# Moving the inputs of the short matmuls, the tiles of the mixer and ten dot products in a three-layer transformer kernel

## The chip, the core and the metric

The kernel runs on one core of one Trainium2 chip. Its engines work side by side: TensorE (PE in the profile, with its weight loads as PEld) multiplies, VectorE (DVE) and ScalarE (ACT) do the arithmetic on vectors, GpSimd (POOL) does a little arithmetic and starts some transfers, SyncE (SP) starts the others. The metric is the time of one execution on the device in microseconds (us), the median of several runs.

## The reference

The sequence is 512 tokens of 1024 features in fp32. Three layers follow each other; every layer adds a mixer and a feed-forward part to the running value `x`.

```python
# layers 0 and 1 (first block); modulation from c: mod = silu(c) @ ada_w[i] + ada_b[i]
h = _modulate(_rmsnorm(x, norm_g[i, 0]), sh1, sc1)
y = _short_conv_mixer(...)  if i == 0 else  _rwkv7_mixer(...)     # i == 1: RWKV-7 scan over tokens
x = x + gt1 * y
h = _modulate(_rmsnorm(x, norm_g[i, 1]), sh2, sc2)
x = x + gt2 * (jnp.square(jax.nn.relu(h @ mlp_w1[i])) @ mlp_w2[i])
# second block
x = x + 0.5 * swiglu(rmsnorm(x, ffn1_norm), w_gate, w_up, w_down)
x = x + concat(retention, differential attention) @ w_out
x = x + memory_cross_attention(rmsnorm(x), rmsnorm(mem), wq, wkv, wo)   # kv = mem(256 tokens) @ wkv
x = x + 0.5 * swiglu(rmsnorm(x, ffn2_norm), w_gate, w_up, w_down)
return rmsnorm(x, final_norm)
```

## The kernel before

**Split products.** All large products are done in fp32r, and every fp32 operand is split in a high part and a low part. The weights come from HBM into the ring `raw`; ACT copies them into a slot of `WHs` (line 1405, the high part), DVE subtracts that from the raw value into a slot of `WLs` (line 2079, the low part). A product of one 128 by 128 block of weights is then three matmuls: high by high, high by low, low by high (lines 782, 786, 788 in `dense`; lines 833, 836, 838 in `fast`). The moving operand has 512 columns (all tokens) in most of them.

**Quads.** In nine products, the ones of kind "s" (`mw2_0a`, `mw2_0b`, `mw2_1a`, `mw2_1b`, `mw2_1c`, `f1d_a`, `f1d_b`, `f2d_a`, `f2d_b`), two blocks of outputs by two halves of the tokens are computed by seven products in place of eight, with 256 columns each. `fast` runs them: four pairs of output blocks, seven units in each pair (counted 0 to 27 through a stage below), five or six blocks of weights in a unit, three matmuls for each. That is 420 matmuls of 256 columns in a stage of depth five (six stages) and 504 in one of depth six (three stages), 4,032 in all. Their moving operand is the tile `HT` (`HT0` in layer 0), which holds the seven combinations of the hidden values. The combinations of weights (units 1, 2, 4 and 6 of a pair) are added by DVE in layer 0 (lines 2088 to 2102) and by accumulating transfers in most of the later stages. Results are drawn from PSUM into `X` by DVE (line 2166, `draw`), one draw for each unit; unit 2 of a pair waits for draw 0, unit 4 for draw 2, unit 5 for draw 1 and unit 6 for draw 4, because they share a PSUM bank (`BEFORE`).

**DVE's order.** Each engine's program is written out by hand and runs in that order. In `dense` of the DVE program, each unit u first does `ahead(u)` (the sums and low parts of weights up to unit u+2), then `after(u)`, if there is one, then the draws of unit u. In layer 0 `after` is `ada_step`: one dot product of 1024 elements on DVE (line 2117), which makes one column of the modulation vector from a tile `ada` that a POOL transfer brought. There are three such tiles, and POOL's next transfer waits for the dot three before it. The first 16 dots are in the start-up; 80 more are spread over layer 0, five of them in `mw2_0a` and five in `mw2_0b`, after units 10, 12, 17, 19 and 24.

**Where tiles lie.** The large tiles have fixed byte offsets in each partition. With RG as the start of the weight ring, `WHs` is at RG + 16384, `WLs` 12288 further, and the work area WK is at RG + 40960. `WHs` and `WLs` are thus 24576 and 12288 bytes below WK, and a block of 128 weights is 512 bytes long. In this text the **distance** of a moving tile is its offset above WK, modulo 512: it is how far its start lies from the start of a block of weights, modulo 512. Rows within a moving tile are multiples of 512 bytes long, so a tile has one distance throughout. `HH` and `HL` (normed inputs), `HM` and `OXH` have distance 0, `HT` has 64, the mixer's inputs `M0H`, `M0L`, `M1H`, `M1L` have 64, and `MNs` (the memory's normed features, moving operand of `wkv`, 256 columns, 384 matmuls) has 0. `LR`, `VY`, `KVA`, `T2` and the tiles `Md`, `Ma`, `Mg` of the mixer (plain fp32 products) have 64 too.

Of the kernel before, what the change touches and what calls it, by code (L numbers as in the profile page):

```python
# [6 lines left out]
F32R = mybir.dt.float32r  # L7
# [17 lines left out]
NADA = 3  # L25
# [480 lines left out]
def build(nc, D, out):  # L506
    ctx = ExitStack()
    with ctx:
# [39 lines left out]
        WK = RG + 40960  # L548

        def at_(name, off, shape, dt=F32):  # L550
            return nc.alloc_sbuf_tensor_at(name, shape, dt, offset=off)
# [8 lines left out]
        HH = at_("HH", WK, [128, 8, 512], F32R)  # L560
        HL = at_("HL", WK + 16384, [128, 8, 512], F32R)
        HID = at_("HID", WK + 32768, [128, 2, 10, 512], F32R)
        HT = at_("HT", WK + 32832, [128, 2, 6, 1792], F32R)
        wsum = at_("wsum", WK + 119040, [128, 768])
        HT0 = at_("HT0", WK + 32832, [128, 2, 5, 1792], F32R)
        wsum0 = at_("wsum0", WK + 104512, [128, 640])
        tmp_ = at_("tmp", WK + 122880, [128, 4, 512])
        cbc = at_("cbc", WK + 131072, [128, 1024])[:, :]
        ada = at_("ada", WK + 107072, [128, NADA, 1024])
        ada1 = at_("ada1", WK + 32768, [128, 16, 1024])  # L570
        HM = at_("HM", WK + 32768, [128, 2, 16, 512], F32R)
        cvt = at_("cvt", WK + 49152, [128, 2 * 528 + 2 * 512])

        HP = at_("HP", WK, [128, 8 * 513])
        MX = [[at_("M%d%s" % (i, n), WK + 16448 + 32768 * i + 16384 * j, [128, 8, 512], F32R) for j, n in enumerate("HL")]
              for i in range(2)]
        ML = [at_("M%df" % i, WK + 32832 + 32768 * i, [128, 8, 512]) for i in range(2)]
        MW = {n: at_("M" + n, WK + o, [128, 8, 512]) for n, o in (("d", 49216), ("a", 65600), ("g", 81984))}
        LR = at_("LR", WK + 16448, [128, 2, 8, 512])
        VY = at_("VY", WK + 49216, [128, 2, 8, 512])  # L580
        KVA = at_("KVA", WK + 81984, [128, 3, 8, 512])
        T64w = at_("T64w", WK + 131136, [128, 2, 512], F32R)
        T2 = at_("T2", WK + 131136, [128, 2, 512])
        T64a = at_("T64a", WK + 81984, [128, 2, 512], F32R)
        GHs = at_("GHs", WK + 4096, [128, 2, 2, 512], F32R)
        nb_ = at_("nb", RG, [128, 9728])

# [3 lines left out]
        atb = at_("atb", WK + 112640, [128, 2, 4, 512])  # L591
        Qx = at_("Qx", WK + 32768, [128, 8, 512])
        MEM = at_("MEM", WK + 73728, [128, 8, 256])
        MNs = at_("MNs", WK + 81920, [128, 2, 8, 256], F32R)
        KTm = at_("KTm", WK + 98304, [128, 8, 256])
        VFm = at_("VFm", WK + 106496, [128, 8, 256])
        MV = at_("MV", WK + 114688, [128, 2, 1024])
# [9 lines left out]
        one = eps6[:, 0:1]  # L607
# [61 lines left out]
        early, late = TOKENS  # L669
        xm = lambda i: (lambda k: (MX[i][0][:, k], MX[i][1][:, k]))  # L670

# [17 lines left out]
        def inputs(src):  # L689
            return HT0 if src[0:5] == "mw1_0" else HT  # L690

# [32 lines left out]
        def pe_program(pe, on):  # L724
# [86 lines left out]
            def fast(name, beside=None):  # L811
                src = name.replace("mw2", "mw1")
                HT = inputs(src)
                for a in range(BLOCKS[name] // 2):
# [4 lines left out]
                    for i in order:  # L819
# [8 lines left out]
                        for k in range(n):  # L828
                            if beside and (name, a) == END:
                                beside(i, k)  # L830
                            w = slice(128 * k, 128 * k + 128)
                            on.wait_ge(*S.at("ch", src, k, g))
                            pe.matmul(o[b], WHs[:, s, w], HT[:, 0, k, x], start=k == 0 and i not in before, stop=False,  # L833
                                      skip_group_check=i in before)
                            on.wait_ge(*S.at("cl", src, k, g))
                            pe.matmul(o[b], WHs[:, s, w], HT[:, 1, k, x], start=False, stop=False, skip_group_check=i in before)  # L836
                            on.wait_ge(*S.at("lo", u))
                            t = pe.matmul(o[b], WLs[:, s, w], HT[:, 0, k, x], start=False, stop=k == n - 1, skip_group_check=i in before)  # L838
                        t.then_inc(*S.up("mm_dense", ("full", name, a, i), ("used", u)))
# [538 lines left out]
        def act_program(act, on):  # L1378
# [240 lines left out]
            def mix_high(t):  # L1619
                i, f = MIXES[t // 8][1], t % 8  # L1620
                on.wait_ge(*S.at("mixb", t))
                act.activation(MX[i][0][:, f], ML[i][:, f], ACT.Copy).then_inc(*S.up("a_mix", ("xhi", t)))  # L1622

# [183 lines left out]
            for m in range(8):  # L1807
                if m in (2, 4):
                    ahead(FIRST["w_o"] - 2 + m // 2, len(WANT))
                on.wait_ge(*S.at("og", m))  # L1810
                act.activation(MX[0][0][:, m], YT[:, m], ACT.Copy).then_inc(*S.up("a_in", ("oghi", m)))
            dense("w_o", residual("w_o"))
# [252 lines left out]
        def dve_program(dve, on):  # L2065
# [38 lines left out]
            def dense(name, evac=None, after=None, part=slice(None)):  # L2104
                limit = HALT if FIRST[name] < HALT else len(WANT)
                for u, _, ended in list(steps(name))[part]:
                    ahead(u, limit)
                    if after:
                        after(u - FIRST[name])
                    for m in ended:  # L2110
                        if evac:
                            evac(m)
# [56 lines left out]
            def residual(name):  # L2169
                waiting = []  # L2170

                def evac(m):
                    of, to, tag = RESIDUAL[name]
                    if isinstance(m, tuple):
                        draw(name, *m)
                        for n, b in waiting:
                            close(name, n, b)
                        waiting[:] = closed(m)
                        if m == (BLOCKS[name] // 2 - 1, 6):
                            for n, b in waiting:  # L2180
                                close(name, n, b)
                        return
                    on.wait_ge(*S.at("full", name, m))
                    if of in ("x0", "back"):
                        on.wait_ge(*S.at("X", of, 7))
                    else:
                        on.wait_ge(*S.at("X", of, m))
                    if isinstance(GATE[name], tuple):
                        on.wait_ge(*S.at("mod", 6 * GATE[name][0] + GATE[name][1]))
                    dve.scalar_tensor_tensor(out=X[:, m], in0=taken(name, m), scalar=gate(name, m), in1=X[:, m], op0=MUL,  # L2190
                                             op1=ADD).then_inc(*S.up("v_evac", ("X", to, m), ("free", name, m)))
                    close(name, m, m)
                return evac
# [155 lines left out]
            def low(src, k, g, x):  # L2349
                on.wait_ge(*S.at("ch", src, k, g))  # L2350
                HT = inputs(src)
                dve.tensor_tensor(HT[:, 1, k, GROUP[g]], x, HT[:, 0, k, GROUP[g]].bitcast(F32), SUB).then_inc(*S.up("v_in", ("cl", src, k, g)))
# [44 lines left out]
            def last_lows(name):  # L2397
                m = BLOCKS[name] - 1
                T = staged(name)
                return low_last(name, m // 2, T[:, 0], T[:, 1], tmp_[:, m % 4])  # L2400

            def mlp(layer, after=None):
                tag = "m%d" % layer
                inverse(tag)
                coefficients(tag, layer, 3, "g%d1" % layer)
                shifted_by_norm(tag, 0)
                shifted(tag, layer, 3, 0)
                shifted_by_norm(tag, 1)
                shifted_by_norm(tag, 2)
                shifted(tag, layer, 3, 1)  # L2410

                def within(i):
                    if i < 5:
                        shifted_by_norm(tag, i + 3)
                    if i < 6:
                        shifted(tag, layer, 3, i + 2)
                    elif after:
                        after(i)
                    if i == 11:
                        on.wait_ge(*S.at("mod", 6 * layer + 5))  # L2420
                        dve.tensor_scalar(ngate[:, 8 * layer:8 * layer + 8], mod[:, 48 * layer + 40:48 * layer + 48], -1.0, None,
                                          MUL).then_inc(*S.up("v_mod", ("ngate", layer)))

                def before_last(name, step):
                    return (lambda i: step(i) if i < LAST[name] - FIRST[name] else None) if step else None

                for part in MLP[layer]:
                    one, two = "mw1_%d%s" % (layer, part), "mw2_%d%s" % (layer, part)
                    if KIND[two] == "s":
                        dense(one, hidden_fast(one), before_last(one, within if part == "a" else after))  # L2430
                        dense(two, last_lows(one)(residual(two)), (lambda i: after(i) if i in (10, 12, 17, 19, 24) else None) if after else None)
                    else:
                        dense(one, hidden(one), within if part == "a" else after)
                        dense(two, residual(two), after)
# [10 lines left out]
            def mix_sum(t):  # L2445
                mu, i, f = *MIXES[t // 8], t % 8
                split = t // 8 in (0, 4, 5)
                x = ML[i][:, f] if split else MW[i][:, f]
                on.wait_ge(*S.at("mixa", t))
# [831 lines left out]
```

## Time and profile before

| | |
|---|---|
| median of 3 runs | 2511.47 us (2507.17 to 2514.07) |
| the profiled execution | 2506.6 us, its span 2504.8 us |
| PE busy in the span | 2442.9 us (98%) |
| DVE busy | 1628.0 us (65%) |
| ACT busy | 1072.9 us (43%) |
| mean granted TensorE clock | 0.992 |

How to read it: a matmul is shown from its start to the modelled end of its pipeline, so matmuls overlap each other (three of 256 columns are in flight at a time) and a busy PE says nothing of the rate. The rate is read from the starts: the time from one start to the next is called the **pitch** below. A start is given to 10 ns, so a pitch is read from two starts that lie 18 matmuls apart. Numbers such as 0.38 in the second column of a timeline are durations of one instruction in us.

### The profile page before, as it was taken

What the parts mean: (1) busy time and instruction counts of PE and PEld (TensorE: products, weight loads), DVE (VectorE), ACT (ScalarE), POOL (GpSimd) and SP (SyncE); (2) the same over time, 40 slices, a digit from 0 to 9 for tenths busy, and PEclk for the clock granted to TensorE, in tenths of its full rate; (3) what the DMA queues carried; (4) which work ended last, traced back from release to release, by engine and by line L of the source; (5) the groups of instructions that cost most, each with busy time, mean ns of one, the idle gap of its engine ahead of it and who ended that gap; (6) DMA issues with size and microseconds to landing.
All of it is one profiled execution on the core that took longest, in us unless ns stands there. A gap on an engine that the chain in (4) does not pass through costs nothing.

```text
span 2504.8 us, 44071 instructions
## 1 busy us (share of the span) xinstructions
PE 2442.9 (98%) x18636; PEld 2084.5 (83%) x18636; DVE 1628.0 (65%) x2639; ACT 1072.9 (43%) x1686; POOL 222.5 (9%) x226
## 2 busy tenths in 40 slices
PE   8999999999999999999999999999999999999998
PEld 7887989876777887798989889889668987889888
DVE  7867978667845445676759657566345744557557
ACT  4225453327643233554456333344256444334334
POOL 0100000100220000000000010111321000011010
PEclk9999999999999999999999999999999999999999
DMA  8664555661210003255545336345212431336335
GB/s 313 197 191 140 168 189 187 195 206 68 93 35 4 4 6 134 77 159 138 130 132 137 105 114 170 96 124 162 67 51 68 137 108 47 97 109 161 117 94 139
DMA packets 101060, 304.67 MB, mean 122 GB/s; under 512 B 11280, under 2 KB 13584, under 8 KB 100352
## 3 DMA queue, kind: packets, MB, share of 16 engines
q1 hardware_dynamic: 80944, 237.38, 29.2%
q0 software_dynamic: 19920, 64.48, 10.7%
q8 instruction: 147, 2.41, 0.4%
q14 instruction: 49, 0.40, 0.1%
HBM read 297.62 MB, written 4.19 MB: 120 GB/s over the span
## 4 chain that ended last, share of the span: by engine, by line
PE 86%; DVE 8%; ACT 3%; issue 2%; DMA 1%; SPq 0%; DVEq 0%; ACTq 0%
PE ps L782 19%; PE ps L788 16%; PE ps L786 16%; PE ps L833 5%; PE ps L838 5%; PE ps L836 5%; PE ps L801 3%; PE ps L798 3%; DVE WLs L2079 2%; PE ps L845 1%; ACT WHs L1405 1%; PE ps L987 1%; PE ps L1000 1%; DVE ada L2117 1%; PE ps L952 1%
## 5 line engine op out<-in xcount | busy, mean ns | idle before, releaser
L2079 DVE TENSOR_TENSOR WLs<-raw,WHs 128x1024 fp32r<-128x1024 f32 (+3 forms) x498 | 510.8, 1026 | 271.4 <-ACT WHs L1405 267.3
L782 PE MATMUL ps<-HH,WHs 128*128 128x512 f32 x1728 | 655.1, 400 | 6.2 <-ACT HH L1485 3.7
L1405 ACT ACTIVATE WHs<-raw 128x1024 fp32r<-128x1024 f32 (+3 forms) x516 | 455.1, 883 | 331.7 <-PE ps L838 145.2
L788 PE MATMUL ps<-HH,WLs 128*128 128x512 f32 x1462 | 570.4, 390 | 2.8 <-DVE WLs L2079 2.8
L786 PE MATMUL ps<-HL,WHs 128*128 128x512 f32 x1462 | 569.4, 389 | 0.0
L782 PEld LDWEIGHTS ps<-HH,WHs 128*128 128x128 f32 x1728 | 324.2, 188 | 78.6 <-issue 13.6
L833 PE MATMUL ps<-HT,WHs 128*128 128x256 f32 x1344 | 377.5, 281 | 4.1 <-DVE X L2166 4.0
L838 PE MATMUL ps<-HT,WLs 128*128 128x256 f32 x1344 | 375.5, 279 | 3.2 <-DVE WLs L2079 2.9
L836 PE MATMUL ps<-HT,WHs 128*128 128x256 f32 x1344 | 374.7, 279 | 0.0
L788 PEld LDWEIGHTS ps<-HH,WLs 128*128 128x128 f32 x1462 | 274.4, 188 | 62.3 <-DVE WLs L2079 4.6
L786 PEld LDWEIGHTS ps<-HL,WHs 128*128 128x128 f32 x1462 | 274.8, 188 | 56.1 <-issue 2.2
L833 PEld LDWEIGHTS ps<-HT,WHs 128*128 128x128 f32 x1344 | 252.3, 188 | 7.5 <-DVE X L2166 6.6
L838 PEld LDWEIGHTS ps<-HT,WLs 128*128 128x128 f32 x1344 | 252.4, 188 | 5.0 <-DVE WLs L2079 5.0
L836 PEld LDWEIGHTS ps<-HT,WHs 128*128 128x128 f32 x1344 | 251.7, 187 | 0.4
L2117 DVE CUSTOM_DVE_ANT_0 ada<-ada,cbc 128x1024 f32<-128x1024 f32 x96 | 117.0, 1219 | 0.1
L3032 POOL DMA_DIRECT2D ada<-in_adaw x80 | 42.2, 528 | 494.7 <-DVE mod L2117 402.2
L3063 POOL TENSOR_TENSOR tmp<-sqa 128x512 f32<-128x512 f32 x26 | 33.6, 1292 | 586.6 <-ACT sqa L1859 586.6
L1451 ACT ACTIVATE sqa<-X 128x512 f32<-128x512 f32 x62 | 38.8, 626 | 102.8 <-DVE X L2190 102.5
L782 PE MATMUL ps<-M0H,WHs 128*128 128x512 f32 x192 | 68.1, 408 | 6.9 <-ACT M0H L1622 3.6
L1532 ACT ACTIVATE HT<-tmp 128x256 fp32r<-128x256 f32 (+1 forms) x100 | 52.2, 530 | 44.5 <-DVE tmp L2746 40.2
L801 PE MATMUL ps<-HL,WHs 128*128 128x512 f32 x266 | 69.3, 391 | 0.0
L798 PE MATMUL ps<-HH,WLs 128*128 128x512 f32 x266 | 68.4, 389 | 0.0
(463 smaller groups left out, 3669.0 us busy)
## 6 DMA issues: line engine op xcount, KB each, us to landing
ada<-in_adaw POOLq DMA_DIRECT2D x80, 512.0 KB, 4.7
raw<-in_f1gu_b SPq DMA_DIRECT2D x20, 512.0 KB, 3.6
raw<-in_f2gu_b SPq DMA_DIRECT2D x20, 512.0 KB, 3.5
raw<-in_f1gu_a_m SPq DMA_DIRECT2D x18, 512.0 KB, 3.5
raw<-in_w_in_m SPq DMA_DIRECT2D x18, 512.0 KB, 3.5
raw<-in_f2gu_a_m SPq DMA_DIRECT2D x18, 512.0 KB, 3.5
ada<-in_adaw SPq DMA_DIRECT2D x16, 512.0 KB, 16.7
raw<-in_cw_in_m SPq DMA_DIRECT2D x16, 512.0 KB, 3.7
```

The costliest lines, as they stand in the source:

```text
L782: pe.matmul(o[m], WHs[:, s, w], hi, start=k == 0, stop=False)
L786: pe.matmul(o[m], WHs[:, s, w], lo, start=False, stop=False)
L788: t = pe.matmul(o[m], WLs[:, s, w], hi, start=False, stop=k == DEPTH_K[name] - 1)
L798: pe.matmul(o[m], WLs[:, s, 128 * c:128 * c + 128], x(k)[0], start=False, stop=False)
L801: t = pe.matmul(o[m], WHs[:, s, 128 * c:128 * c + 128], x(k)[1], start=False, stop=False)
L833: pe.matmul(o[b], WHs[:, s, w], HT[:, 0, k, x], start=k == 0 and i not in before, stop=False, skip_group_check=i in before)
L836: pe.matmul(o[b], WHs[:, s, w], HT[:, 1, k, x], start=False, stop=False, skip_group_check=i in before)
L838: t = pe.matmul(o[b], WLs[:, s, w], HT[:, 0, k, x], start=False, stop=k == n - 1, skip_group_check=i in before)
L1405: act.activation(WHs[:, SLOT[v], 0:n], piece(v), ACT.Copy).then_inc(*S.up("w_hi", ("hi", v)))
L1532: act.activation(inputs(src)[:, 0, k, GROUP[g]], x, ACT.Copy).then_inc(*S.up("a_in", ("ch", src, k, g)))
L2079: dve.tensor_tensor(WLs[:, s, 0:n], piece(v), WHs[:, s, 0:n].bitcast(F32), SUB).then_inc(*S.up("w_lo", ("lo", v)))
L2117: dve.tensor_tensor_reduce(tile, tile, cbc, 1.0, 0.0, MUL, ADD, mod[:, u:u + 1]).then_inc(*S.up("v_mod", ("dot", u)))
```

## The change

The quads' inputs `HT` and `HT0` move up by 128 bytes, to distance 192, and with them the tiles that follow them (`wsum0`, `ada`). The mixer's tiles move up by 128 bytes as well: `M0H`, `M0L`, `M1H`, `M1L` to distance 192, and all the plain tiles of the mixer with them. `MNs` moves from WK + 81920 to WK + 32960, distance 192, into space that earlier held projections of the attention. The five dots of `mw2_0a`, and the five of `mw2_0b`, stand after units 3, 10, 17, 24 and 26 in place of 10, 12, 17, 19 and 24.

```diff
-        HT = at_("HT", WK + 32832, [128, 2, 6, 1792], F32R)
+        HT = at_("HT", WK + 32960, [128, 2, 6, 1792], F32R)
...
-        HT0 = at_("HT0", WK + 32832, [128, 2, 5, 1792], F32R)
-        wsum0 = at_("wsum0", WK + 104512, [128, 640])
+        HT0 = at_("HT0", WK + 32960, [128, 2, 5, 1792], F32R)
+        wsum0 = at_("wsum0", WK + 104640, [128, 640])
...
-        ada = at_("ada", WK + 107072, [128, NADA, 1024])
+        ada = at_("ada", WK + 107200, [128, NADA, 1024])
...
-        MX = [[at_("M%d%s" % (i, n), WK + 16448 + 32768 * i + 16384 * j, [128, 8, 512], F32R) for j, n in enumerate("HL")]
+        MX = [[at_("M%d%s" % (i, n), WK + 16576 + 32768 * i + 16384 * j, [128, 8, 512], F32R) for j, n in enumerate("HL")]
...
-        ML = [at_("M%df" % i, WK + 32832 + 32768 * i, [128, 8, 512]) for i in range(2)]
-        MW = {n: at_("M" + n, WK + o, [128, 8, 512]) for n, o in (("d", 49216), ("a", 65600), ("g", 81984))}
-        LR = at_("LR", WK + 16448, [128, 2, 8, 512])
-        VY = at_("VY", WK + 49216, [128, 2, 8, 512])
-        KVA = at_("KVA", WK + 81984, [128, 3, 8, 512])
-        T64w = at_("T64w", WK + 131136, [128, 2, 512], F32R)
-        T2 = at_("T2", WK + 131136, [128, 2, 512])
-        T64a = at_("T64a", WK + 81984, [128, 2, 512], F32R)
+        ML = [at_("M%df" % i, WK + 32960 + 32768 * i, [128, 8, 512]) for i in range(2)]
+        MW = {n: at_("M" + n, WK + o, [128, 8, 512]) for n, o in (("d", 49344), ("a", 65728), ("g", 82112))}
+        LR = at_("LR", WK + 16576, [128, 2, 8, 512])
+        VY = at_("VY", WK + 49344, [128, 2, 8, 512])
+        KVA = at_("KVA", WK + 82112, [128, 3, 8, 512])
+        T64w = at_("T64w", WK + 131264, [128, 2, 512], F32R)
+        T2 = at_("T2", WK + 131264, [128, 2, 512])
+        T64a = at_("T64a", WK + 82112, [128, 2, 512], F32R)
...
-        MNs = at_("MNs", WK + 81920, [128, 2, 8, 256], F32R)
+        MNs = at_("MNs", WK + 32960, [128, 2, 8, 256], F32R)
...
-                        dense(two, last_lows(one)(residual(two)), (lambda i: after(i) if i in (10, 12, 17, 19, 24) else None) if after else None)
+                        dense(two, last_lows(one)(residual(two)), (lambda i: after(i) if i in (3, 10, 17, 24, 26) else None) if after else None)
```

## Rows read from the trace of the kernel before

**Rows 1.** The page: the chain that ended last, by engine.
```profile
PE 86%; DVE 8%; ACT 3%; issue 2%; DMA 1%; SPq 0%; DVEq 0%; ACTq 0%
```

**Rows 2.** Timeline of PE in mw2_1a: start, duration, line, tiles; 18 starts apart.
```profile
1110.20 0.28 PE L838 MATMUL ps<-HT,WLs 128*128 128x256 f32 x1
...
1112.32 0.28 PE L838 MATMUL ps<-HT,WLs 128*128 128x256 f32 x1
```

**Rows 3.** Timeline of PE in f1d_b, 18 starts apart.
```profile
1690.11 0.28 PE L833 MATMUL ps<-HT,WHs 128*128 128x256 f32 x1
...
1692.15 0.28 PE L833 MATMUL ps<-HT,WHs 128*128 128x256 f32 x1
```

**Rows 4.** Timeline of PE in wkv, 18 starts apart.
```profile
2000.24 0.28 PE L782 MATMUL ps<-MNs,WHs 128*128 128x256 f32 x1
...
2002.40 0.28 PE L782 MATMUL ps<-MNs,WHs 128*128 128x256 f32 x1
```

**Rows 5.** Timeline of PE, 512 columns: cw_out (HM), wv (M0H), 18 starts apart each.
```profile
160.27 0.39 PE L788 MATMUL ps<-HM,WLs 128*128 128x512 f32 x1
...
164.35 0.39 PE L788 MATMUL ps<-HM,WLs 128*128 128x512 f32 x1
...
592.08 0.39 PE L782 MATMUL ps<-M0H,WHs 128*128 128x512 f32 x1
...
596.20 0.39 PE L782 MATMUL ps<-M0H,WHs 128*128 128x512 f32 x1
```

**Rows 6.** Timeline of PEld in mw2_1a: the weight load beside rows 2's first matmul.
```profile
1110.20 0.19 PEld L833 LDWEIGHTS ps<-HT,WHs 128*128 128x128 f32 x1
```

**Rows 7.** Timeline of PE after stalls in mw2_0a and mw2_1c, 18 starts apart each.
```profile
290.08 0.38 PE L838 MATMUL ps<-HT,WLs 128*128 128x256 f32 x1 [0.36 <-DVE WLs L2079]
...
292.30 0.28 PE L838 MATMUL ps<-HT,WLs 128*128 128x256 f32 x1
...
1315.96 0.38 PE L833 MATMUL ps<-HT,WHs 128*128 128x256 f32 x1 [0.34 <-DVE X L2166]
...
1318.11 0.28 PE L833 MATMUL ps<-HT,WHs 128*128 128x256 f32 x1
```

**Rows 8.** Windows, quad stages 0a, 0b, 1b, 1c, f1d_b: span, busy by engine, clock, DMA.
```profile
260.90:314.10 53.20, 51.14 (x422) 49.90 (x421) 52.11 (x88) 23.80 (x34) 2.64 (x5) 1.00 0.54 172
368.50:421.40 52.90, 50.63 (x421) 49.35 (x420) 50.98 (x87) 23.81 (x34) 2.64 (x5) 1.00 0.53 167
...
1206.80:1257.50 50.70, 50.03 (x422) 49.62 (x421) 42.28 (x69) 24.04 (x34) 5.27 (x6) 1.00 0.64 168
1311.90:1365.10 53.20, 51.23 (x421) 49.78 (x420) 50.68 (x87) 33.94 (x55) 5.23 (x6) 1.00 0.61 154
...
1668.70:1717.00 48.30, 48.14 (x422) 47.93 (x421) 46.46 (x82) 30.89 (x48) 5.18 (x6) 1.00 0.66 167
```

**Rows 9.** Timeline of DVE in mw2_0a: draw 4, the dot of unit 19, draw 25.
```profile
272.23 0.48 DVE L2166 SCALAR_TENSOR_TENSOR X<-ps,ngate,X 128x256 f32<-128x256 f32 x1
...
300.17 1.22 DVE L2117 CUSTOM_DVE_ANT_0 ada<-ada,cbc 128x1024 f32<-128x1024 f32 x1
...
311.68 0.48 DVE L2166 SCALAR_TENSOR_TENSOR X<-ps,ngate,X 128x256 f32<-128x256 f32 x1
```

**Rows 10.** Timeline of PE in mw2_0a: starts of units 4, 6 and 27, and a stall in unit 22.
```profile
269.78 0.39 PE L833 MATMUL ps<-HT,WHs 128*128 128x256 f32 x1 [0.66 <-DVE X L2166]
...
273.42 0.28 PE L833 MATMUL ps<-HT,WHs 128*128 128x256 f32 x1
...
303.44 0.38 PE L838 MATMUL ps<-HT,WLs 128*128 128x256 f32 x1 [0.56 <-DVE WLs L2079]
...
312.21 0.39 PE L833 MATMUL ps<-HT,WHs 128*128 128x256 f32 x1
```

**Rows 11.** Groups by line and form, the RWKV mixer (560 to 1025 us): plain fp32 products.
```profile
L1013 PE MATMUL ps<-ident,KVA 64*64 64x64 f32 x512 | 15.6, 220 | 2.1 <-issue 2.1
...
L1073 PE MATMUL ps<-sqa,KVA 64*64 64x64 f32 x224 | 8.1, 218 | 0.2 <-issue 0.2
```

## The prediction

> **What bounds the kernel now.** First the page: PE is busy for nearly the whole span and holds 86% of the chain that ended last [rows 1]. So I read at what rate PE runs, from the timeline: two starts 18 matmuls apart, divided by 18. In mw2_1a that is 2.12 us / 18, a pitch of 117.8 ns for 256 columns at distance 64 [rows 2]. In f1d_b the same tile and lines run at 2.04 / 18 = 113.3 ns [rows 3]. In wkv, distance 0, it is 2.16 / 18 = 120.0 ns [rows 4]. So the pitch of the same matmul has three values, and distance goes with them. With 512 columns the order is another: HM at distance 0 has 4.08 / 18 = 226.7 ns, the mixer's M0H at 64 has 4.12 / 18 = 228.9 [rows 5]. A weight load starts within 10 ns of a matmul [rows 6], so weights and moving columns are read from SBUF at the same time; which of them wait for each other, and why, no row shows.
>
> The second thing to see is that the pitch at distance 64 is locked. Both stalls of rows 7 are followed by a first matmul of 0.38 us; after the one in mw2_0a 18 starts take 2.22 us, after the one in mw2_1c 2.15 us [rows 7]. That is one slow first step of 0.22 us and 17 at 117.8, or at 113.3. The value then stays until the next stall. Along the whole timeline of PE it is 113.3 in three stretches (377.7 to 392.8, 1316.2 to 1319.4, 1676.3 to 1717 us), about 520 of the 4,032 quad matmuls, and near 117.8 in almost all others. By stage this reads as 48.30 us in f1d_b against 50.70 in mw2_1b, with as many matmuls [rows 8].
>
> Third, two stages are held by DVE: it is busy for 52.11 of 53.20 us in mw2_0a and for 50.98 of 52.90 in mw2_0b [rows 8]. mw2_1c is near it (50.68 of 53.20).
>
> **The change part by part.** The sums are made against the profiled execution, 2506.6 us (span 2504.8 and 1.8 around it). It lies 4.9 us below the median of 2511.5, and outside the runs shown; I carry every difference over to the median unchanged.
>
> *Quads, distance 64 to 192.* No row shows distance 192. The bounds are the dearest and the cheapest pitch of 256 columns, 120.0 and 113.3 ns [rows 3, 4]. I take 113.3: going from 0 to 64 the pitch fell, and it is a value which this very tile already takes when its start falls right. It counts only where PE sets the pace. mw2_1a, f1d_a and f2d_a have 504 matmuls each, mw2_1b and f2d_b 420 each, and some 60 of f1d_b are at 117.8: 2,412 in all, times 4.45 ns = 10.7 us. f1d_b already runs through at 113.3 with DVE busy for 46.46 of 48.30 us, so weights and transfers keep up at that rate. In mw2_1c DVE leaves 2.5 us idle; I count 0.9 for it. Together 11.6 us. At 120.0 it would be 2,412 x 2.2 = 5.3 us of loss and another 2.6 us in the stretches of f1d_b and mw2_1c that are now at 113.3 (about 390 x 6.7 ns).
>
> *wkv, distance 0 to 192.* 384 matmuls: at 113.3, 6.7 ns each, 2.6 us gained; at 117.8, 0.8; at 120.0 nothing. I take 2.6, as for the quads. MNs now lies where the attention's projections were. Its writers are late in their own engines' order, behind the attention's last reads, and Qx, which overlaps it, is written behind wq, which follows wkv on PE. I see no new wait; none is written.
>
> *The mixer's split tiles, 64 to 192.* 768 matmuls of 512 columns in wv, wk, wr and w_o. Bounds: 226.7 and 231.7 ns, which is the slowest of the three steps in the pattern that repeats within rows 5's second pair (592.08, 592.31, 592.53, 592.76). I take the middle of 226.7 and 228.9: 768 x 1.1 = 0.9 us gained; the ends are 1.7 gained and 2.1 lost.
>
> *The mixer's plain tiles.* The plain products show no sign of distance: KVA against a tile of constants and against `sqa`, two unlike pairs, take 220 and 218 ns [rows 11]. Nothing, and within 0.5 us either way. DVE and ACT read and write the moved tiles; I found no difference by tile in their durations and count nothing.
>
> *The dots.* A dot holds DVE for 1.22 us [rows 9], and DVE has no room in mw2_0a. Pairs 1 and 2 carry two dots each now, and PE stalls in the pair after: 0.36 us idle at unit 15 [rows 7], 0.56 at unit 22 [rows 10], both behind a low part that DVE made too late. With one dot in each of pairs 0, 1 and 2 both go. What is late next: the dot after unit 3 stands ahead of draws 3 and 4, and unit 6 must wait for draw 4. That ends at 272.23 + 0.48 = 272.71 now and would end at 273.93; unit 6 starts at 273.42 [rows 9, 10]. So PE loses 0.5 us there and about 0.15 for the restart. At the end, the dot after unit 26 is behind everything that the last unit waits for, so it runs beside the next stage's first unit of 5.4 us and costs nothing there; if it held up the low parts of that stage, 1.3 us a stage. POOL's next ada transfer waits for a dot and follows it to the new place; three tiles and 7 units (12 us) between most dots cover that, and 24 and 26, which lie 3.5 us apart, have two tiles ready.
>
> The stage's end is set by unit 27, at 312.21 now, right behind draw 25 (311.68 + 0.48) [rows 9, 10]. At 117.8 it would start at 269.78 + 23 units of 15 x 0.1178 + 0.8 (restart 0.15, unit 6) = 311.2, a gain of 1.0 us. At 113.3 PE would be ready earlier and draw 25 decides: one dot fewer ahead of it (1.22), and of the 1.1 us that DVE idles in the stage (53.20 less 52.11, [rows 8]) I take 0.45 as filled, so 1.7 us. mw2_0b, part of which is already at 113.3, gets 0.8 and 1.7. So the dots bring 1.8 us alone, 3.4 with the faster pitch.
>
> Sum of the forecast: 11.6 + 2.6 + 0.9 + 3.4 = 18.5 us. 2506.6 becomes 2488.1, and the median 2511.5 - 18.5 = 2493.
>
> **A rule against this.** The rows show one matmul at 113.3, 117.8 and 120.0 ns by distance and by start. The Trainium skill ("SBUF — State Buffer", section "SBUF: two separate sides") says that engines contend only at the port pair shared by VectorE and GpSimd, and that PE never waits on anyone there. By that rule distance would be worth nothing; three pitches for one matmul speak against it, but it leaves the third rival below standing. The page "TensorE: Matmul & The Clock Gate" (section "Back-to-back issue gap") gives N/2.4 + 2.5 ns; for 256 columns that would be 109.2, an estimate by which the quads would gain 2,412 x 8.6 = 20.7 us and not 10.7, and no run here shows such a pitch for them.
>
> **The rivals.** *Half locked.* The start after a stall still picks the lock, as in rows 7, only more often the fast one. Half of the pitch gain: 5.8 + 1.7 + 0.5 + 2.6 = 10.6 us, 2501.
>
> *Nothing new in the pitch.* Distance counts only modulo 128 or less, so 192 is 64 again: quads stay at 117.8, the mixer at 228.9, wkv goes to 117.8. For it: the only tile rows at 64 are mostly at 117.8. Gain 1.8 + 0.8 = 2.6 us, 2509.
>
> *A slower lock.* At 192 the streams meet as they do at 0, and the 113.3 stretches go too. It decides wherever PE sets the pace: 5.3 + 2.6 in the quads, 2.1 in the mixer, less 1.8 of the dots: 8.2 us lost, 2520. For it: the mixer's 512 columns got slower from 0 to 64 (226.7 to 228.9), so farther isn't better for every stream. Against it: 256 columns did the opposite.
>
> **How the numbers follow.** A measurement of this kernel can tell 0.3% from no change, 7.5 us: below 2504 is faster, above 2519 slower. Forecast (every stage locked fast) 0.40; half locked 0.16; nothing new 0.27; slower lock 0.17. The range takes the forecast with its own spread (mixer at either end, runs a few us apart), half locked, nothing new and the edge of the last: 2485 to 2512, which leaves out 0.15 above and 0.05 below, where the pitch falls under 113.3. Faster is the forecast and two thirds of half locked, 0.51; slower three quarters of the last, 0.13; the rest, 0.36, within 0.3%.
>
> **What would show it.** Right: starts in mw2_1a, f1d_a and f2d_a 18 apart in 2.04 us, those stages some 2.2 us shorter, wkv at 2.04, no stall at units 15 and 22 of mw2_0a and mw2_0b, and a short one at unit 6. Wrong: 2.12 or 2.16 us in these places; a stall of more than 1 us in the first pair; a new wait ahead of MNs; or low parts of mw1_0b that come late behind the dot of unit 26.

## The result and the profile after

The changed kernel takes 2502.18 us (median of 10 runs, 2496.60 to 2507.77) where the kernel before, run beside it, takes 2509.16 us (10 runs, 2504.54 to 2517.27). The ratio is 0.9968 with a 95% interval of 0.9954 to 0.9983: 8.0 us less, between 4.3 and 11.5; by the medians 7.0 us. The forecast was 18.5 us less. The chain of waits looks as it did (the first fence is from the page of the changed kernel; [rows 1] show the same line before), so PE sets the end as before.

```profile
span 2500.5 us, 44071 instructions
...
PE 87%; DVE 7%; ACT 3%; issue 2%; SPq 1%; DMA 1%; DVEq 0%; ACTq 0%
```

Windows of the quads' stages in the changed kernel (start and end, length, then busy time and instructions of PE, PEld, DVE, ACT, POOL, then the granted clock, DMA share and GB/s): mw2_0a, mw2_0b, mw2_1a, mw2_1b, mw2_1c, f1d_a, f1d_b. [rows 8] have five of them before.

```profile
261.70:313.60 51.90, 50.09 (x421) 49.15 (x420) 51.10 (x85) 24.05 (x34) 2.12 (x4) 1.00 0.53 167
368.00:419.70 51.70, 49.93 (x421) 48.87 (x421) 49.85 (x84) 24.05 (x34) 2.12 (x4) 1.00 0.50 164
1094.60:1152.40 57.80, 57.77 (x506) 57.46 (x505) 46.87 (x69) 26.85 (x34) 5.19 (x6) 1.00 0.64 173
1206.80:1255.90 49.10, 48.31 (x422) 47.91 (x421) 42.14 (x69) 24.00 (x34) 5.31 (x6) 1.00 0.66 174
1310.30:1363.10 52.80, 50.34 (x422) 48.95 (x421) 50.55 (x87) 33.94 (x55) 5.25 (x6) 1.00 0.61 155
1499.90:1559.30 59.40, 59.40 (x505) 59.36 (x505) 46.54 (x70) 25.84 (x32) 5.18 (x6) 1.00 0.61 160
1668.10:1716.40 48.30, 48.13 (x421) 47.92 (x420) 46.41 (x82) 30.81 (x48) 5.22 (x6) 1.00 0.65 168
```

Here the time is seen to come from some stages and not from others. mw2_0a fell from 53.2 to 51.9, mw2_0b from 52.9 to 51.7, mw2_1b from 50.7 to 49.1; mw2_1a from 59.67 to 57.76, f2d_b from 52.17 to 50.66 (these, and all times of stages to two digits below, from the first start of the stage to the next start behind its last matmul). But f1d_a and f2d_a, with 504 matmuls each, stay at 59.36 us to the hundredth. The nine stages together go from 488.9 to 480.9 us. One restart can move a single stage as much: at distance 64 mw2_1b took 49.07 and 48.94 us in two of the kernels below, and at 192 f1d_b took 49.91 in two, in place of 48.32 here. So one profile of a stage does not give the worth of a distance; the counts over all kernels below do. The rate is read again from two starts 18 apart, in the timeline of PE of the changed kernel: mw2_1a, f1d_a, wkv and the mixer's wv.

```profile
1110.23 0.28 PE L833 MATMUL ps<-HT,WHs 128*128 128x256 f32 x1
...
1112.27 0.28 PE L833 MATMUL ps<-HT,WHs 128*128 128x256 f32 x1
...
1500.30 0.28 PE L833 MATMUL ps<-HT,WHs 128*128 128x256 f32 x1
...
1502.42 0.28 PE L833 MATMUL ps<-HT,WHs 128*128 128x256 f32 x1
...
2000.28 0.28 PE L782 MATMUL ps<-MNs,WHs 128*128 128x256 f32 x1
...
2002.32 0.28 PE L782 MATMUL ps<-MNs,WHs 128*128 128x256 f32 x1
...
588.88 0.40 PE L782 MATMUL ps<-M0H,WHs 128*128 128x512 f32 x1
...
593.08 0.40 PE L782 MATMUL ps<-M0H,WHs 128*128 128x512 f32 x1
```

mw2_1a: 2.04 us / 18 = 113.3 ns, where [rows 2] have 2.12. f1d_a: 2.12 / 18 = 117.8, at the same distance. wkv: 2.04, where [rows 4] have 2.16. The mixer: 4.20 / 18 = 233.3 ns, dearer than the 4.12 of [rows 5]. So distance 192 knows the same two pitches of 256 columns as distance 64; only which of them a stretch takes has changed, and the mixer's 512 columns became slower, not faster. Worked out from the mean pitch, (117.20 - 113.33) / 4.45 and (115.38 - 113.33) / 4.45, 87% of the quads' undisturbed matmuls were at the slow pitch before and 46% are now.

The dots did what the steps said. Timeline of mw2_0a in the changed kernel: the dot after unit 3 and draw 4 on DVE, then unit 5's last start and unit 6's first on PE.

```profile
271.97 1.22 DVE L2117 CUSTOM_DVE_ANT_0 ada<-ada,cbc 128x1024 f32<-128x1024 f32 x1
...
274.37 0.48 DVE L2166 SCALAR_TENSOR_TENSOR X<-ps,ngate,X 128x256 f32<-128x256 f32 x1
...
274.05 0.28 PE L838 MATMUL ps<-HT,WLs 128*128 128x256 f32 x1
274.90 0.39 PE L833 MATMUL ps<-HT,WHs 128*128 128x256 f32 x1 [0.57 <-DVE X L2166]
```

Draw 4 starts 12.67 us after the stage's first matmul (261.70) where it was 11.33 [rows 8, 9], and unit 6 at 13.20 where it was 12.52 [rows 10]: 0.68 us later, for which 0.65 was forecast. From there to the end of the stage the timeline shows no other idle time of PE; the stalls at units 15 and 22 [rows 7, 10] are gone. One longer step of 0.19 us is left, at 287.0 us, and the stage runs at 117.8 ns behind it, where it had 113.3 ahead: so short an interruption is enough to change the pitch.

### The profile page after: what moved, and what is told of

The parts are those of the page before. It is cut to its first block, busy times and chain, and to the rows that moved or that the text cites. A ratio compares the mean times of both kernels' runs of the same rounds, so it can differ in the third digit from the quotient of the medians.

```text
span 2500.5 us, 44071 instructions
## 1 busy us (share of the span) xinstructions
PE 2441.6 (98%) x18636; PEld 2080.0 (83%) x18636; DVE 1627.1 (65%) x2639; ACT 1074.4 (43%) x1686; POOL 223.3 (9%) x226
## 4 chain that ended last, share of the span: by engine, by line
PE 87%; DVE 7%; ACT 3%; issue 2%; SPq 1%; DMA 1%; DVEq 0%; ACTq 0%
PE ps L782 19%; PE ps L788 16%; PE ps L786 16%; PE ps L833 5%; PE ps L838 5%; PE ps L836 5%; PE ps L798 3%; PE ps L801 3%; DVE WLs L2079 2%; PE ps L845 1%; PE ps L987 1%; ACT WHs L1405 1%; PE ps L1000 1%; SPq L3102 1%; DMA raw<-in_cw_in_k 1%
## 5 line engine op out<-in xcount | busy, mean ns | idle before, releaser
L833 PE MATMUL ps<-HT,WHs 128*128 128x256 f32 x1344 | 376.3, 280 | 5.8 <-DVE X L2166 5.8
L836 PE MATMUL ps<-HT,WHs 128*128 128x256 f32 x1344 | 374.0, 278 | 0.0
L833 PEld LDWEIGHTS ps<-HT,WHs 128*128 128x128 f32 x1344 | 252.6, 188 | 9.6 <-DVE X L2166 8.8
L836 PEld LDWEIGHTS ps<-HT,WHs 128*128 128x128 f32 x1344 | 252.3, 188 | 0.4
```

## The experiments

Each kernel is compared with the kernel before on the same chip. A stretch runs from one interruption of PE's stream to the next. The first start of a stage is called its opening, the first behind an interruption a restart. "First step" is the time from the first to the second start of a stretch, in ns of the trace's stamps; a stretch is "fast" at 113.3 and "slow" at 117.8.

**The dots alone**, in the kernel before.

```diff
-... if i in (10, 12, 17, 19, 24) else None) if after else None)
+... if i in (3, 10, 17, 24, 26) else None) if after else None)
```

> The kernel before with the new places of the ten dots and nothing else. Theory (after's gain is the pitch of the short matmuls less a dearer mixer, and the dots give a little): the 0.64 to 0.84 us stalls at units 15 and 22 of mw2_0a and mw2_0b are gone, one near 0.8 us comes at unit 6 of each; both stages together 1 to 2 us shorter, all other quad stages at 117.8 ns except by the chance of a start. Rival (the dots carry the whole gain of after): 5 us or more below before.

Ratio 1.0003 [0.9989, 1.0017]. The two stages became shorter, mw2_0a from 53.22 to 52.13 and mw2_0b from 52.91 to 52.21: 1.1 and 0.7 us, and the steps had 1.0 and 0.8 for the dots alone. The time of the kernel does not show 1.8 us: the 31 runs of the kernel before, beside it, lie up to 17 us apart (2503.18 to 2520.56).

**The mixer alone**, at distance 192 in the kernel before.

```diff
-        LR = at_("LR", WK + 16448, [128, 2, 8, 512])
+        LR = at_("LR", WK + 16576, [128, 2, 8, 512])
```

(and so for its other tiles).

> The kernel before with only the mixer's tiles 128 bytes up (distance 192 for the split ones). Theory: wv, wk, wr and w_o run at 231.7 ns per matmul of 512 columns where before has 229.2, so 1.9 us are lost there, and nothing in the scan between them: +2 us. Rival (the plain tiles of the scan are slower too, as the 2.3 us between 750 and 950 us in after suggest): +4 us, with the scan stretch more than 2 us longer.

Ratio 1.0018 [1.0005, 1.0031]: this part alone costs time, 4.5 us with 1.3 to 7.8. The split matmuls show the 233 ns of the changed kernel, again 4.20 us for 18 starts in wv. They make up some 2 to 3 us of the 4.5 (next run). The rival of this expectation, that the scan between the input products and w_o is slower too, is not settled: from the last input product to the first matmul of w_o the four profiles with the mixer at 192 take 219.8 to 220.7 us and the seven at 64 take 215.3 to 218.4, on average 2.9 us apart. But the surplus lies in another part of the stretch in each of the four, and the two profiles at 256 (below) have 221.0 and 217.6.

**The mixer taken back** to distance 64 in the changed kernel.

> The changed kernel with the mixer's tiles put back to distance 64. Theory: the split matmuls of the mixer return to 229.2 ns, 2 us below after, near 2500 and 9 us below before. Rival (the scan is slower too): 4 us below after, 11 below before. Rival (mixer costs nothing): the same as after, 7 us below before.

2501.46 us, ratio 0.9963 [0.9947, 0.9978]; 18 starts in wv take 4.12 us again. Against the changed kernel's 0.9968 the difference is too small for the time to show. The 768 split matmuls take 191.0 to 194.5 us, each up to the next start, in seven profiles with the mixer at 64, on average 193.15, and 193.1 to 196.5 in four at 192, on average 195.47. So 192 costs the mixer's split tiles about 2.3 us, in place of the 0.9 us gain of the sum. The spread comes in part from the clock: 23 to 37 of the 768 steps take 0.43 us, and in the stretches in which they lie the granted clock is 0.50 (read in two of the profiles). The steps below 0.26 us alone, some 700 of them, have a mean of 229.1 to 229.5 ns in the seven profiles and 233.3 or 233.4 in the four: 700 x 4.0 ns = 2.8 us.

**A nudge ahead of four stages.** Stages are entered from a stream of 512 columns without a stall. A small matmul of ones by ones, into the bank that the next matmul overwrites, shifts their start, with another width in each.

```diff
+NUDGE = {'mw2_1a': 32, 'f1d_a': 128, 'f2d_a': 64, 'f2d_b': 16}
...
                             o[b] = bank(name, a, b, hold=True)[:, 0:256]
+                            if a == 0 and i == 0 and name in NUDGE:
+                                pe.matmul(o[b][:, 0:NUDGE[name]], ones[:, :], ones[:, 0:NUDGE[name]], start=True, stop=True)
```

> The changed kernel with one small matmul of ones by ones (fp32, 32, 128, 64 and 16 columns) ahead of the first matmul of mw2_1a, f1d_a, f2d_a and f2d_b; its result is overwritten by the next. It breaks the unbroken stream in which these stages are entered from the 512-column product ahead. Theory (distance 192 makes the fast pitch likely after any break, and only the entry from a stream of 512 columns always falls into the slow one): f1d_a and f2d_a, which run through at 117.8 in after, go to 113.3 and to about 57.4 us from 59.4; mw2_1a and f2d_b keep or gain some tenths; in all 3 to 4 us below after, 10 to 11 below before. Rival (these two stages are slow for a reason of their own, such as their depth of six or their data): they stay at 117.8 and the time is that of after.

2502.72 us, ratio 0.9967 [0.9953, 0.9981]. mw2_1a behind 32 columns and f2d_b behind 16 opened fast, each with a first step of 199 ns; f1d_a behind 128 and f2d_a behind 64 opened slow with 201, and stayed so to their last matmul. Timeline of PE at the start of f1d_a in this kernel (three lines are added above, so L836 here is L833 above):

```profile
1501.60 0.38 PE L825 MATMUL ps<-ones 128*128 128x128 f32 x2
1501.74 0.36 PE L836 MATMUL ps<-HT,WHs 128*128 128x256 f32 x1
1501.94 0.28 PE L839 MATMUL ps<-HT,WHs 128*128 128x256 f32 x1
...
1504.06 0.28 PE L839 MATMUL ps<-HT,WHs 128*128 128x256 f32 x1
```

2.12 us for 18 starts. So what stands ahead of the first matmul decides how the stage runs. The 3 to 4 us of the expectation did not come. Whether f1d_a and f2d_a were slow by these two widths or by something of their own stayed open.

**16 or 32 columns ahead of all nine stages**, mixer at 64.

```diff
+NUDGE = {'mw2_0a': 16, 'mw2_0b': 32, 'mw2_1a': 16, 'mw2_1b': 32, 'mw2_1c': 16, 'f1d_a': 16, 'f1d_b': 32, 'f2d_a': 32, 'f2d_b': 16}
```

> The changed kernel, mixer's tiles back at distance 64, and one small matmul of ones by ones ahead of the first matmul of nine stages of the quads, 16 columns wide in mw2_0a, mw2_1a, mw2_1c, f1d_a and f2d_b, 32 wide in mw2_0b, mw2_1b, f1d_b and f2d_a (its result is overwritten). Theory (the phase in which a stretch starts picks one of two pitches, and it holds until the next stall): f1d_a and f2d_a, 504 matmuls each without a stall, run at 113.3 ns from the first group and take 57.1 us each in place of 59.36, 504 x 4.45 ns = 2.2 us; the openings of the other stages gain 0.1 us each; the kernel takes some 2496.5 us. Rival (something of these two stages themselves holds them at 117.8, and 128 and 64 columns failed for that reason): both stay at 59.4 us and the time stays at 2501.

2493.52 us, ratio 0.9941 [0.9926, 0.9956]. Start of f1d_a, and its window:

```profile
1490.20 0.29 PE L825 MATMUL ps<-ones 128*128 128x16 f32 x2
1490.34 0.36 PE L836 MATMUL ps<-HT,WHs 128*128 128x256 f32 x1
1490.54 0.28 PE L839 MATMUL ps<-HT,WHs 128*128 128x256 f32 x1
...
1492.58 0.28 PE L839 MATMUL ps<-HT,WHs 128*128 128x256 f32 x1
```

```profile
1490.30:1547.50 57.20, 57.20 (x507) 57.20 (x506) 46.06 (x70) 25.86 (x32) 5.18 (x6) 1.00 0.63 165
```

2.04 us for 18 starts, and 57.20 us for the stage in place of 59.36; f2d_a 57.21. The nudge differs from the one before only in its width, and the two stages run at the fast pitch to the end. So their slowness was that of the start, not their own. A nudge costs 0.14 us to the next start and a first step of 0.20 in place of 0.113, 0.23 in all, which leaves 2.0 us of gain in each of the two. All nine openings were fast. f2d_b shows the other side: it lost the fast pitch at its stall ahead of unit 4 and needed 52.03 us again.

**The same nine nudges at distance 64**, in the kernel before.

> The kernel before, all tiles at its distances, with the same nine small matmuls. Theory (the start picks the pitch, and the distance only moves which starts hit the fast one): the nudged openings can go fast at distance 64 too, f1d_a and f2d_a 57.1 us, the kernel some 2504 to 2505. Rival (distance 192 is what lets a nudged start go fast): f1d_a and f2d_a stay at 59.4 at distance 64 and the kernel at 2509.

2509.78 us, ratio 1.0010 [0.9999, 1.0021]. All nine openings slow, first step 202 to 204; f1d_a 59.44 us. Start of f1d_a:

```profile
1500.18 0.29 PE L825 MATMUL ps<-ones 128*128 128x16 f32 x2
1500.32 0.36 PE L836 MATMUL ps<-HT,WHs 128*128 128x256 f32 x1
1500.53 0.28 PE L839 MATMUL ps<-HT,WHs 128*128 128x256 f32 x1
...
1502.64 0.28 PE L839 MATMUL ps<-HT,WHs 128*128 128x256 f32 x1
```

The same work ahead, the same width, and 2.11 us for 18 starts: start and distance decide together.

**Other distances**, one for each group of stages, in the changed kernel.

```diff
-        HT = at_("HT", WK + 32960, [128, 2, 6, 1792], F32R)
+        HT = at_("HT", WK + 33024, [128, 2, 6, 1792], F32R)
+        HT1 = at_("HT1", WK + 33088, [128, 2, 6, 1792], F32R)
+        HT2 = at_("HT2", WK + 33216, [128, 2, 6, 1792], F32R)
...
-            return HT0 if src[0:5] == "mw1_0" else HT
+            return HT0 if src[0:5] == "mw1_0" else {"f1": HT1, "f2": HT2}.get(src[0:2], HT)
```

(`HT0` and `MNs` at 128, the mixer at 320.)

> The changed kernel with every group of stages at a distance of its own: mw2_0a and mw2_0b at 128, mw2_1a to mw2_1c at 256, f1d_a and f1d_b at 320, f2d_a and f2d_b at 448, wkv's streams at 128, mixer's split tiles at 320. Theory (only distance 0 modulo 512 is of its own kind: 120.0 ns and 226.7 ns; all others know the two pitches 113.3 and 117.8): every stage shows 113.3 or 117.8 and no third value, mixer 229 to 232 ns. Rival (what counts is the distance modulo 128, in which 64 and 192 are alike): mw2_0a, mw2_0b, mw2_1a to mw2_1c and wkv go at 120.0 as wkv did at distance 0, f1 and f2 as in the changed kernel, mixer as at 64.

2507.46 us in one run. Timeline of PE, 18 starts apart: wkv at 128, mw2_1a at 256, f1d_b at 320, f2d_b at 448 (`HT1` and `HT2` are printed as HT).

```profile
2000.10 0.28 PE L784 MATMUL ps<-MNs,WHs 128*128 128x256 f32 x1
...
2002.24 0.28 PE L784 MATMUL ps<-MNs,WHs 128*128 128x256 f32 x1
...
1110.06 0.28 PE L835 MATMUL ps<-HT,WHs 128*128 128x256 f32 x1
...
1112.22 0.28 PE L835 MATMUL ps<-HT,WHs 128*128 128x256 f32 x1
...
1690.10 0.28 PE L835 MATMUL ps<-HT,WHs 128*128 128x256 f32 x1
...
1692.14 0.28 PE L835 MATMUL ps<-HT,WHs 128*128 128x256 f32 x1
...
2470.10 0.28 PE L835 MATMUL ps<-HT,WHs 128*128 128x256 f32 x1
...
2472.14 0.28 PE L835 MATMUL ps<-HT,WHs 128*128 128x256 f32 x1
```

At 256 it is 2.16 us, the 120.0 ns of distance 0 [rows 4]; at 128 it is 2.14, in a pattern of five unlike steps whose mean is 118.7; at 320 and 448 the two pitches of 64 and 192 come back, with f1d_a and f2d_a slow from their start. The theory that only distance 0 is of its own kind fell. The rival was right in its main point, that multiples of 128 take the longest with 256 columns, but 128 and 256 are not alike. The mixer at 320 runs at 4.12 us for 18 starts, as at 64, and not 4.20 as at 192. All these readings agree with a distance that counts modulo 256: 0 and 256, 64 and 320, 192 and 448 are alike in them.

**All addresses 64 bytes up**, weights and tiles together.

```diff
-        SQ = (nc.sbuf_base + 31) // 32 * 32
+        SQ = (nc.sbuf_base + 31) // 32 * 32 + 64
```

> The changed kernel with weights and tiles all 64 bytes further up: distances as in the changed kernel, absolute addresses 64 more. Theory (the address relative to the weights counts): mixer's split matmuls 231.7 ns and the hidden streams of 512 columns 226.7 and 228.9 as in the changed kernel; the quads in two pitches, mostly fast after a stall. Rival (the absolute address counts): mixer's tiles now lie where distance 256 would have put them, and the tiles at distance 0 where 64 would have, so HM goes from 226.7 towards 229 and mixer leaves 231.7.

2497.25 us in one run. Timeline of PE in wv, 18 starts apart:

```profile
587.76 0.39 PE L782 MATMUL ps<-M0H,WHs 128*128 128x512 f32 x1
...
591.96 0.39 PE L782 MATMUL ps<-M0H,WHs 128*128 128x512 f32 x1
```

The mixer's 18 starts take 4.20 us, as in the changed kernel, HM's pitch is 226.7 ns, and the quads behave as in the changed kernel (f1d_a and f2d_a 59.36 us, the other stages within 0.5 us of it). So what counts is the place relative to the weights, not the absolute address.

**Nine widths, at distance 64 and at 192.**

```diff
+NUDGE = {'mw2_0a': 4, 'mw2_0b': 8, 'mw2_1a': 24, 'mw2_1b': 40, 'mw2_1c': 48, 'f1d_a': 64, 'f1d_b': 96, 'f2d_a': 112, 'f2d_b': 128}
```

> The kernel before, tiles at distance 64, with a small matmul of ones by ones ahead of the first matmul of each stage of the quads, of another width in each: 4 columns in mw2_0a, 8 in mw2_0b, 24 in mw2_1a, 40 in mw2_1b, 48 in mw2_1c, 64 in f1d_a, 96 in f1d_b, 112 in f2d_a, 128 in f2d_b. Theory (only the phase of the start counts, and the distance moves the good phases): some of the nine openings go at 113.3 ns here, other widths than at distance 192. Rival (at distance 64 a start from a running TensorE never takes the fast pitch): all nine openings 117.8, f1d_a and f2d_a 59.4 us.

> The changed kernel with the mixer's tiles back at distance 64 and the same nine widths. Theory (narrow first, wide too late): 4, 8 and 24 columns open fast as 16 and 32 did, 64 and more open slow as 64 and 128 did, the edge lies at 40 or 48; f1d_a and f2d_a stay at 59.4 us, mw2_0a to mw2_1a open at 113.3. Rival (any matmul ahead of it will do, and the two slow ones were those stages' own): all nine open at 113.3, but f1d_a and f2d_a ran at 57.2 with other widths, which speaks against it.

At 64 all nine opened slow: the theory, that only the phase has to be another there, fell; the kernel took 2506.84 us in its one run. At 192 it took 2493.38, in one run too; 4 and 8 columns opened fast, 24, 40, 48, 64, 96, 112 and 128 slow. f1d_a behind 64 and f2d_a behind 112 took 59.44 us, with the mixer at 64 as in the run with 16 and 32 columns, so for these two only the width ahead of them differs from the run in which they took 57.2. The expectation missed at 24: 32 columns opened fast at all nine openings that had them in other runs, so it is no matter of narrow and wide. Over all kernels at distance 192, 31 of 31 openings behind 4, 8, 16 or 32 columns were fast and 9 of 9 behind the other widths slow; 4, 8, 24, 40, 48, 96 and 112 columns stood ahead of one opening each. Openings without a nudge were slow in 32 of 32 stages at 192, and in 27 of 27 at 64.

What a stall does can be counted in the same way, over all restarts in the quads with a first step of 215 ns or more and nine undisturbed steps behind it. The last three rows are grouped by what was found:

| | fast | slow |
|---|---|---|
| distance 64, five kernels | 12 | 113 |
| distance 192, eight kernels | 150 | 37 |
| 192, first step 220, 223, 224, 229, 230 | 71 | 0 |
| 192, first step 221, 222 | 79 | 12 |
| 192, first step 225 to 227 | 0 | 25 |

At 192 the fast stretches often begin with a few uneven steps (119, 121, 116, 114, 114 ns, then 113.3 for good); at 64 a stretch has its pitch from the second step on.

**The mixer at 256**, with the nine nudges.

> The changed kernel with the nine small matmuls of 16 and 32 columns as in the run with them, and the mixer's tiles at distance 256 in place of 64. Theory (the distance modulo 256 sets the pitches, and 0 and 256 are alike): the mixer's split matmuls fall from 229.1 to the 226.7 ns of HM at distance 0, 768 x 2.4 ns = 1.8 us, and the kernel takes some 2491.5 us. Rival (the mixer's 229 comes from the work that runs beside it, and only 192 makes it worse): 229.1 stays and the kernel takes 2493.5.

2495.23 us, ratio 0.9945 [0.9931, 0.9958]. Timeline of PE in wv, 18 starts apart:

```profile
587.91 0.39 PE L783 MATMUL ps<-M0H,WHs 128*128 128x512 f32 x1
...
591.99 0.39 PE L783 MATMUL ps<-M0H,WHs 128*128 128x512 f32 x1
```

4.08 us / 18 = 226.7 ns, the pitch of HM at distance 0 [rows 5], as the theory had it. With 512 columns the pitch is least at 0 and 256, where it is greatest with 256 columns. The 1.8 us of the expectation do not show in the time, and the 768 matmuls took 191.3 us, within the 191.0 to 194.5 seen at distance 64.

**More nudges**, behind the stalls too, 13 on top of the nine of the run before, all 16 columns wide.

```diff
-                            if a == 0 and i == 0 and name in NUDGE:
+                            if (a == 0 or a == 1 and name[-1] != "a" or a == 1 and name == "mw2_1a" or name in ("mw2_0a", "mw2_0b", "mw2_1c")) and i == order[0] and name in NUDGE:
```

> The kernel with the mixer at 256 and the small matmuls, now all 16 columns wide, and also at the start of the second block of seven units in mw2_1a, mw2_1b, f1d_b and f2d_b and of every block in mw2_0a, mw2_0b and mw2_1c, 13 more. Theory (a stretch that lost the fast pitch in a stall gets it back at the next chosen start): the fast share after the stalls goes to nearly 1 in mw2_1c and f2d_b, where 0.46 and 0.14 were seen, 420 x 2.4 ns = 1.0 us and 341 x 3.8 ns = 1.3 us, against 13 x 0.09 us = 1.2 us for the matmuls: about 1 us less than without them. Rival (amid a running stage the small matmul meets other phases and opens slow as often as fast): no gain, and 1.2 us lost.

2493.30 us, ratio 0.9939 [0.9924, 0.9954]. All 13 went fast; here the one in f2d_b:

```profile
2442.11 0.29 PE L825 MATMUL ps<-ones 128*128 128x16 f32 x2
2442.25 0.36 PE L836 MATMUL ps<-HT,WHs 128*128 128x256 f32 x1
...
2442.92 0.28 PE L841 MATMUL ps<-HT,WLs 128*128 128x256 f32 x1
...
2444.96 0.28 PE L841 MATMUL ps<-HT,WLs 128*128 128x256 f32 x1
```

f2d_b took 50.74 us, and 52.03 where its stall had left it slow. In the profile of the kernel with the mixer at 256 and nine nudges the stall had left it fast, and it took 50.51. All nine stages together: 475.9 us with nine nudges, 476.8 with 22. The price in the expectation, 0.09 us each, was too low: 13 x 0.23 = 3.0 us, which the starts won back in part; and mw2_1a, already fast, went from 57.63 to 58.38, with a slow stretch after a later interruption. The three versions with nudges and their intervals, 0.9941, 0.9945 and 0.9939, can't be told apart; their ratios lie 0.23 to 0.29% below that of the changed kernel, and all three beat the kernel before.

## Why the prediction was wrong

By its own steps, from the two profiles. The sum of the forecast was 18.5 us; the terms as the profiles show them come to 8.4 us (8.0 in the quads with the dots, 2.1 in wkv, less 1.7 in the mixer's split tiles), and the time by its ratio to 8.0. That these two agree is chance in part, as the spans of the same two profiles differ by only 4.3 us (2504.8 and 2500.5): the scan took 1.5 us longer, the part ahead of mw2_0a 0.9 and the part between mw2_1c and f1d_a 1.5. The last of these takes 135.5 to 138.7 us in profiles at 64 and 135.5 to 137.2 at 192, so it moves by itself.

- **Quads, 11.6 us.** This step failed: "I take 113.3: ... it is a value which this very tile already takes when its start falls right", times 2,412 matmuls. The first half holds, 113.3 is what a good start gives, at 192 as at 64. The second, that at 192 every start would be a good one, was wrong. f1d_a and f2d_a, 1,008 of the 2,412 and 4.5 us of the sum, are entered without a stall from the stream of 512 columns, and such a start was slow in every profile at 64 and at 192. The same holds for the opening of each other stage until its first stall, and after stalls about one in five still goes slow. With the dots 15.0 us were forecast and 8.0 came. That the starts were the cause is shown by the run with 16 and 32 columns ahead: f1d_a then takes 57.20 us in place of 59.36, f2d_a 57.21: 2.16 and 2.15 us, where 504 x 4.45 ns = 2.24 was counted. The loss bounded at 120.0 did not occur.
- **wkv, 2.6 us.** Near in size: 50.09 us from first to last start became 47.95, 2.1 us; its opening and one stretch stayed at 117.8. This hung on a start too: in seven of the eight kernels at 192 its last long stretch was fast, and in the one with 16 and 32 columns ahead of the quads it was slow and wkv took 49.10. No new wait stood ahead of `MNs`.
- **The mixer's split tiles, 0.9 us gained.** Wrong in sign. 18 starts took 4.20 us, 233.3 ns, above the upper bound of 231.7, which had been read from a step inside a repeating pattern at another distance. The price is 1.7 us between the two profiles and 2.3 on average over the kernels at either distance, or 2.8 by the steps below 0.26 us alone.
- **The plain tiles, 0.** Open. The scan, in which they are used, was 1.5 us longer in the changed kernel's profile, and on average 2.9 over the kernels at 192, against 0.5 at most in the prediction; the profiles at 256 and the places of the surplus do not bear out a price by distance, and no run moved these tiles alone.
- **The dots, 3.4 us.** The mechanism held in each link: the stalls at units 15 and 22 went, unit 6 waited for draw 4 (0.68 us against 0.65), the dot after unit 26 cost the next stage nothing (the time from the end of mw2_0a to the start of mw2_0b is 54.4 us before and after). Alone they brought 1.1 and 0.7 us. The 1.7 a stage with the fast pitch were not reached, since mw2_0a was slow again from 287 us on: 53.22 to 51.87. With a chosen start it went to 51.15.

Of the rivals, "half locked" comes nearest to what happened: "The start after a stall still picks the lock, as in rows 7, only more often the fast one." It had a chance of 0.16, and its 10.6 us lie in the measured interval of 4.3 to 11.5. That its 2501 is so near to 2502.18 is luck in part: the median of three runs from which it counts, 2511.5, lies 2.3 us above that of ten, and it gives the mixer 0.5 us of gain where 1.7 or more were lost. The same rows, a first step of 0.22 us and then either pitch, stood ahead of the sum as the second thing to see; the forecast did not follow them to the stages in which PE never stalls. "A slower lock" fell. "Nothing new" has its mechanism right in one point, that distances which differ by a multiple repeat, but 64 and 192 differ in what a start becomes.

Distance is worth something: with the same instructions in the same order the mixer's pitch was 226.7, 228.9 and 233.3 ns at distances 256, 64 and 192. The rule set against the change was that of the Trainium skill ("SBUF — State Buffer", section "SBUF: two separate sides"), by which PE never waits on anyone there. What the prediction drew from it, that distance would be worth nothing, did not hold; whether PE waited on another engine, no run shows. Why the place beside the weights matters stays open; that PE waits for the other of its own two reads is a guess that was not tried. The least pitch of the quads and of wkv in any undisturbed stretch was 113.3 ns. The prediction's other estimate, 109.2 ns, which no stretch shows, goes by a formula that the Trainium skill ("TensorE: Matmul & The Clock Gate", section "Back-to-back issue gap") gives for an isolated matmul; in a stream of weight loads and matmuls, it says there, both set the spacing.

## What to carry to other kernels

When one instruction shows two pitches in one profile, find out what picks them, and count every stretch by how it begins: a stage that is entered without a stall keeps the pitch of its entry to the end. A value that a tile "already takes" is worth only as many matmuls as have a start that leads to it, and a start can be chosen: a 16-column matmul ahead of a stage cost 0.23 us and won 2.2 in one of 504 matmuls. A placement that helps one width of the moving operand must be looked at apart for the other, as 192 helped 256 columns and hurt 512.

## What the runs showed of the hardware that was not expected

- The pitch of these matmuls depends on the address of the moving tile relative to the weights, here modulo 256 bytes as far as tried: 256 columns 120.0 ns at 0 and 256, 118.7 at 128, and 113.3 or 117.8 at 64, 192, 320 and 448; 512 columns 226.7 at 0 and 256, 228.9 at 64 and 320, 233.3 at 192. Moving weights and tiles together by 64 bytes changed none of those that it was tried on (192 and 0).
- At 64 and 192 the pitch is picked within the first few steps of a stretch and holds until the next interruption, over 503 matmuls in f1d_a. At 192 first steps of 223 and 224 ns stood ahead of the fast one in every case (56) and 225 to 227 in none (25); at 64, 113 of 125 restarts were slow, 223 and 224 ns among them (46 of 49).
- Ahead of an opening at 192, 4, 8, 16 and 32 columns made it fast (31 of 31) and 24, 40, 48, 64, 96, 112 and 128 slow (9 of 9); at 64 no width of the eleven tried made it fast.
